# The gate product of a convolution branch kept in token order, with the sorting matmuls reading every fourth token

**Profile.** The page is one execution under the profiler, slowest core; times in us unless marked ns, Lnnn a source line. Parts: engine busy times, 40 slices in busy tenths (PEclk is TensorE's granted clock), DMA queues, the critical chain, the costliest instruction groups (busy, mean ns, idle before and its releaser), DMA issues.

```text
span 2126.2 us, 41698 instructions; the slowest of 8 cores (2112.4 to 2126.2 us)
## 1 busy us (share of the span) xinstructions
PE 1895.9 (89%) x14744; PEld 1228.6 (58%) x14744; DVE 899.9 (42%) x2061; ACT 1023.0 (48%) x1935; POOL 221.0 (10%) x421
## 2 busy tenths in 40 slices
PE   6889898859989989988869999999999885999996
PEld 3455466645657756756656556656655654655663
DVE  2220457774352152156774342052116777345213
ACT  2232458775643231248886631251234888565122
POOL 1010011100021110001100001001010110000100
PEclk9999899979989989989979999999998997999998
DMA  9599547724399999656864545576553764424541
GB/s 182 95 171 159 85 78 135 128 55 80 73 176 168 171 177 181 109 90 112 143 116 70 126 74 100 90 149 112 97 102 55 128 116 80 79 41 80 100 70 68
DMA packets 78072, 234.91 MB, mean 110 GB/s; under 512 B 8080, under 2 KB 25360, under 8 KB 77456
## 3 DMA queue, kind: packets, MB, share of 16 engines
q0 software_dynamic: 60048, 208.53, 58.4%
q1 hardware_dynamic: 17824, 23.71, 3.9%
HBM read 428.78 MB, written 13.38 MB: 208 GB/s over the span
## 4 chain that ended last, share of the span: by engine, by line
PE 74%; DVE 10%; ACT 6%; DMA 5%; issue 4%; DVEq 0%; POOL 0%; ACTq 0%; SPq 0%; POOLq 0%
PE ps L554 60%; PE ps L723 5%; DMA ring<-wgu 3%; PE ps L576 2%; PE ps L660 1%; ACT L856 1%; PE ps L569 1%; DVE x_b L1128 1%; DVE yg_b L1126 1%; PE ps L637 1%; PE ps L648 1%; PE ps L563 1%; DMA ring<-taps 1%; DVE yg_a L1109 1%; DVE x_a L1128 1%
## 5 line engine op out<-in xcount | busy, mean ns | idle before, releaser
L554 PE MATMUL ps<-yg_a,ring 128*128 128x384 bf16 x2976 | 525.0, 334 | 19.7 <-DMA ring<-wgu 9.4
L554 PE MATMUL ps<-yg_b,ring 128*128 128x384 bf16 (+1 forms) x2976 | 458.1, 310 | 7.0 <-DVE Gp_a L1151 3.4
L554 PEld LDWEIGHTS ps<-yg_a,ring 128*128 128x128 bf16 x2976 | 295.4, 100 | 224.8 <-issue 46.8
L554 PEld LDWEIGHTS ps<-yg_b,ring 128*128 128x128 bf16 x2976 | 290.3, 98 | 151.4 <-issue 11.6
L856 ACT ACT_TABLE_LOAD x173 | 222.0, 1283 | 4.1 <-PEq L311 1.1
L554 PE MATMUL ps<-big_a,ring 128*128 128x384 bf16 x1248 | 214.6, 326 | 0.0
L554 PE MATMUL ps<-big_b,ring 128*128 128x384 bf16 (+2 forms) x1504 | 201.2, 286 | 4.9 <-DMA ring<-kTs 2.5
L1138 DVE TENSOR_TENSOR big_b<-Cp_b,ps 128x384 bf16<-128x384 f32 (+1 forms) x132 | 67.2, 509 | 291.6 <-PE ps L554 279.0
L908 ACT ACTIVATE Cp_a<-ps 128x384 f32<-128x384 f32 x132 | 64.7, 490 | 253.7 <-PE ps L554 243.8
L1138 DVE TENSOR_TENSOR big_a<-Cp_a,ps 128x384 bf16<-128x384 f32 x132 | 72.5, 553 | 250.7 <-PE ps L554 249.8
L554 PEld LDWEIGHTS ps<-big_b,ring 128*128 128x128 bf16 x1504 | 129.9, 98 | 67.1 <-issue 7.6
(11 more groups left out here) (263 smaller groups left out, 2443.7 us busy)
## 6 DMA issues: line engine op xcount, KB each, us to landing
ring<-wgu POOLq DMA_DIRECT2D x132, 512.0 KB, 10.5
ring<-wd POOLq DMA_DIRECT2D x66, 512.0 KB, 6.3
ring<-win POOLq DMA_DIRECT2D x48, 512.0 KB, 9.6
ring<-taps POOLq DMA_DIRECT2D x48, 512.0 KB, 7.9
ring<-wout POOLq DMA_DIRECT2D x24, 512.0 KB, 9.9
ring<-kTs POOLq DMA_DIRECT2D x16, 512.0 KB, 15.8
ring<-vs POOLq DMA_DIRECT2D x16, 512.0 KB, 15.4
ring<-taps POOLq DMA_DIRECT2D x24, 256.0 KB, 7.4
```

The source lines that it names most:

```text
L554: ins = pe.matmul(out, l, m, start=(k == 0), stop=(k == n - 1))
```

**Old kernel.**

| | before |
|---|---|
| median of 3 runs | 2129.95 us |
| profiled execution, time / span of its slowest core | 2127.77 / 2126.2 us |
| PE busy (matmuls) | 1895.9 us, 89% |
| PEld busy (weight loads, overlapping PE) | 1228.6 us, 58% |
| DVE busy | 899.9 us, 42% |
| ACT busy | 1023.0 us, 48% |
| chain that ended last | PE 74%, DVE 10%, ACT 6%, DMA 5%, issue 4% |
| granted TensorE clock, mean by core | 0.943 to 0.951 |

**Reference program.**

```python
z = h @ p['w_in']
z_x, z_g, z_v, z_gate = jnp.split(z, [D_LRU, 2 * D_LRU, 2 * D_LRU + D_CONV], axis=-1)
...
glu = z_v * jax.nn.sigmoid(z_gate)
c, new_conv31 = causal_dwconv(glu, conf_conv_buf, ...)   # 31 taps along the tokens, channel by channel
y_conf = jax.nn.silu(layernorm(c, ...))
out = jnp.concatenate([y_lru, y_conf], axis=-1) @ p['w_out']
```

**Change tried.** The product is written to `Gp` as one run of n tokens, from runs of its two inputs. The sorting matmul's moving operand becomes a view of the same buffer with a step of four elements. Sizes, counts, waits and buffers stay as they are.

```diff
+        def flat3(ap):
+            return ap.rearrange("p g j -> p (g j)")
...
                 for f in range(4):
                     for p in range(4):
-                        ins = pe.matmul(bv[:, f, :jn], sel[:, f, 96 - 32 * p:224 - 32 * p], g.Gp[c % 2][:, p, :jn], start=(p == 0), stop=(p == 3))
+                        ins = pe.matmul(bv[:, f, :jn], sel[:, f, 96 - 32 * p:224 - 32 * p], by_phase(flat3(g.Gp[c % 2][:])[:, :4 * jn])[:, p, :], start=(p == 0), stop=(p == 3))
...
-                dve.scalar_tensor_tensor(out=g.Gp[c % 2][:, :, :n // 4], in0=by_phase(g.tg[:, :n]), scalar=1.0, in1=by_phase(z5[:, :n]), op0=ALU.add,
+                dve.scalar_tensor_tensor(out=flat3(g.Gp[c % 2][:])[:, :n], in0=g.tg[:, :n], scalar=1.0, in1=z5[:, :n], op0=ALU.add,
                                          op1=ALU.mult).then_inc(*dve_mix.up("G", si, sid, c))
```

**Estimate beforehand.** The prediction took TensorE to set the mixer's pace, idle between blocks mostly for VectorE and ScalarE. From 2130 us it took 6 us for the quicker product and added 0 for the strided sorting: 2124 us, range 2110 to 2150.

**Outcome.** New time over old: 1.0063, so slower.

| | before | after |
|---|---|---|
| median | 2131.97 us (5 runs) | 2145.21 us (5 runs) |
| ratio, 95% interval | | 1.0063 [1.0048, 1.0077] |
| profiled execution, time / span of its slowest core | 2127.77 / 2126.2 us | 2143.34 / 2141.8 us |
| PE busy | 1895.9 us | 1927.1 us |
| PE not busy (span less busy) | 230.3 us | 214.7 us |

What follows compares the result with a forecast made beforehand.

Steps and rivals of the forecast that it cites:

- the added term: TensorE's 768 sorting matmuls reading every fourth bf16 value: likeliest at full pace, so 0 us added.
- The case set aside: Sorting matmuls pay 0.35 ns per column: up to 25 us on TensorE, 2149 us; slower by over 0.3% had chance 0.22.
- The gain of the product: VectorE's gate product in the mixers: 846 to 555 ns each, at most 14 us of VectorE over 48 products.
- 40% of it, 6 us: Share of the product's 14 us VectorE saving counted as showing, through a shorter queue ahead of what the convolutions wait for.
- list of waits that VectorE ended last: TensorE's waits in the first mixer stretch that VectorE ended last: 3.4, 4.6 and 2.1 us, together 10.1 us.

**Why the prediction was wrong.**

**The main cause.** The sorting matmuls, reading every fourth bf16 value as their moving operand, run at half pace: 16 of them take 1.39 us instead of 0.68 us, and all 768 keep TensorE busy for 71.7 us instead of 38.8 us. With this read alone and the old product the kernel was at 1.0073 [1.0060, 1.0087] of its time before, the whole change at 1.0065 [1.0048, 1.0081] on the same chip. Contiguous sorting issued twice, which adds the same TensorE time without any stride, gave 1.0074 [1.0058, 1.0090].

**The step that failed: the added term was set to 0.** The prediction said that no row reads a moving operand just so, and took it as likeliest that a step of 8 bytes goes at full pace; in the place of that 0 the runs showed 33 us of TensorE time. A kernel whose four groups of sorting matmuls read the same buffer at steps 1 to 4 measured 43, 45, 63 and 85 ns per matmul of 96 columns. The last two are 576 and 768 bytes passed over, 9 bytes per ns both times; at step 2 (384 bytes) that rate would give 43 ns, just what the columns take anyway. The Trainium skill ("Advanced Engine Details and Errata", SBUF Cachelines) says that SBUF has 16-byte lines and that at least two hits on a line are needed to absorb the access latency. In this case two were not enough: at step 4 two bf16 values fall into 16 bytes and the pace is halved, while the four values of step 2 kept it. Counted in those lines, steps 3 and 4 both come to 1.8 ns a line; that is the 9 bytes per ns once more, and no run here shows that the line is the cause.

**The case set aside was the right one.** The prediction named the strided read at 0.35 ns per column, from the gaps in the Ys matmuls, as the strongest way to end slower, up to 25 us and 2149 us. (Ys holds the 16 sample requests; its matmuls read two values of each, with a gap of eight.) The row was the right neighbour and its 0.35 ns nearly right: the sorting pays (87 - 43) / 96 = 0.46 ns per column, 33 us in all. It should have been the central case, since the one strided read that could be seen did cost time. Its price came out low, probably because 32 columns with gaps were set against 64 contiguous ones; 32 contiguous columns were not measured. Counted in bytes passed over, the same row comes closer: 16 requests at 20 bytes are 320 bytes in about 35 ns, again 9 bytes per ns, and at that rate the 768 bytes of a sorting matmul take 84 ns. Whether the bytes set the pace of the Ys matmuls was not tested. That 2149 us lies so near the measured 2145 us is in part luck: the price was too low, all of it was let through, and 6 us was taken off for a gain that did not show.

**What was left out: about half of the added TensorE time hides.** In the profiled executions TensorE's busy time rose by 31.2 us, its time without work fell by 15.6 us, and the span rose by the other 15.6 us. A second profiled execution of the changed kernel had 41.0 us more busy time and a span 20.4 us longer, and the strided read alone 39.2 us and 18.8 us: about half each time, each set against the one profile of the kernel before. The sorting stands right ahead of the gate matmuls (L677 before, L680 after), where TensorE waited for ScalarE and VectorE. The kernel before, all waits of TensorE over the whole span (us in total, times, longest):

```profile
PE ps L677 <- ACT TX_b L927: 10.4, 4, 3.3
...
PE ps L677 <- DVE qsum_b L1280: 7.4, 1, 7.4
...
PE ps L677 <- DVE xcb_b L1219: 6.6, 5, 3.6
```

and the kernel after:

```profile
PE ps L680 <- ACT TX_b L930: 6.3, 4, 2.6
PE ps L680 <- DVE qsum_b L1283: 5.8, 1, 5.8
PE ps L680 <- DVE xcb_b L1222: 4.9, 5, 2.9
```

24.4 us became 17.0 us, and 17.9 us with the strided read alone: the longer sorting fills 6.5 us of a wait that was there already. Where the rest of the 15.6 us lies was not followed. The doubled contiguous sorting shows the same exchange, 29.7 us more busy for 16 us more time. Whether the share is fixed is open.

**The gain of the product was sized right on VectorE and probably too large at the end.** 846 ns became 555 ns, as the forecast took it from a neighbouring operation, and VectorE's busy time fell by 11.2 us (at most 14 us was said). That 40% of it, 6 us, would show at the end had no row behind it and was not seen: with the slow sorting under it the quicker product is worth 2 us by the middles of two overlapping intervals, and alone, with contiguous reads, 3 us (ratio 0.9987 [0.9972, 1.0002], which leaves 6 us and nothing both open). The product ended only one wait of TensorE, 3.4 us before; with the product alone made quicker that wait was still there:

```profile
PE ps L557 <- DVE Gp_a L1154: 3.1, 1, 3.1
```

The forecast's list of waits that VectorE ended last, 10.1 us, also left out one of 1.7 us in the same stretch, which doesn't change its sum.

The longer sorting made VectorE wait longer. Who waited for the sorting in the kernel before (us, times):

```profile
  DVE Y_a L1208: 2.9, 4
```

after:

```profile
  DVE Y_a L1211: 11.4, 12
  DVE Y_b L1211: 1.3, 4
```

and with the strided read alone, the product as slow as before (844 ns):

```profile
  DVE Y_a L1211: 10.0, 10
  DVE Y_b L1211: 2.1, 2
```

The cast to Y is the next thing that VectorE does with the sorted values. Its waits rose by 9.8 us in the whole change and by 9.2 us with the strided read alone, so they come with the longer sorting and are not where the product's saved time went; with the quicker product alone they were 3.3 us, against 2.9 us before. Why that saved time shows so little at the end stays open beyond the one wait above.

**What to carry to other kernels.**

When a reordering is moved from one engine's operands to another's, price it on the engine that receives it, and set any strided read of a moving operand against a measured pace before calling it free, counted in bytes passed over: here a step of 2 in bf16 was free and a step of 4 doubled the time of the matmul. Time added to the engine that bounds a stage counts, less the waits that it fills (33 us became 12 to 16 us here). Time taken from another engine is priced by the waits of the first that it ends: here 11.2 us less of VectorE gave 2 to 3 us by the middles, and nothing at all isn't ruled out.

**What the runs showed of the hardware.**

The pace of a matmul of 96 bf16 columns with a strided moving operand: 43 ns at step 1, 45 ns at step 2, 63 ns at step 3, 85 to 87 ns at step 4, at a granted clock of 1.00. Steps 3 and 4 come to about 9 bytes of address per ns and partition; steps above 4, other types and a lower clock were not measured. The mean duration of one matmul rose only from 206 to 266 ns, so that column of the profile hides a halved pace; the starts show it.
